# Products of the identity that nobody reads, put into the choice of blocks of a hybrid decoder step

**Trace summary.** The page is one execution under the profiler, slowest core; times in us unless marked ns, Lnnn a source line. Parts: engine busy times, 40 slices in busy tenths (PEclk is TensorE's granted clock), DMA queues, the critical chain, the costliest instruction groups (busy, mean ns, idle before and its releaser), DMA issues. The chain is left out here.

```text
span 1856.1 us, 23079 instructions
## 1 busy us (share of the span) xinstructions
PE 1701.3 (92%) x8230; PEld 1255.7 (68%) x8230; DVE 1058.1 (57%) x2049; ACT 634.2 (34%) x1145; POOL 136.5 (7%) x237
## 2 busy tenths in 40 slices
PE   6799999999999999997688795899999999959998
PEld 1587877877787778773576694444545545858886
DVE  0378766865686568655258666655555542843332
ACT  3424435332633263225151462333333332120010
POOL 3111110000000000000131000000000001100000
PEclk9799999999999999999689655999999997559999
DMA  8637675454545474545272101101001002424331
GB/s 277 204 108 232 219 247 193 158 188 174 199 156 191 168 198 157 199 170 175 60 214 86 38 22 39 44 20 34 12 6 29 1 1 60 140 101 132 126 125 58
DMA packets 142832, 230.27 MB, mean 124 GB/s; under 512 B 14502, under 2 KB 95559, under 8 KB 142278
## 3 DMA queue, kind: packets, MB, share of 16 engines
q1 hardware_dynamic: 114627, 160.72, 27.3%
q0 software_dynamic: 16560, 54.86, 8.1%
q10 hardware_dynamic: 11531, 13.22, 2.3%
HBM read 175.01 MB, written 56.15 MB: 125 GB/s over the span
## 5 line engine op out<-in xcount | busy, mean ns | idle before, releaser
L665 PE MATMUL ps<-h_hi,w_hi 128*128 128x512 f32 x832 | 338.2, 406 | 0.0
L667 PE MATMUL ps<-h_lo,w_hi 128*128 128x512 f32 x832 | 326.2, 392 | 0.0
L666 PE MATMUL ps<-h_hi,w_lo 128*128 128x512 f32 x832 | 325.7, 391 | 0.0
L2317 PE MATMUL ps<-pT,values 128*65 128x512 f32 x412 | 212.4, 598 | 0.0
L2381 ACT ACTIVATE pT<-ps 128x512 f32<-128x512 f32 x206 | 123.0, 597 | 259.6 <-PE ps L2304 158.8
L2462 DVE TENSOR_REDUCE part_max<-ps 128x1 f32<-128x512 f32 (+3 forms) x211 | 140.6, 676 | 111.9 <-PE ps L2339 52.8
L1056 DVE SCALAR_TENSOR_TENSOR c_acc<-c_u,par,c_acc 128x512 f32<-128x512 f32 x240 | 180.2, 751 | 7.0
L665 PEld LDWEIGHTS ps<-h_hi,w_hi 128*128 128x128 f32 x832 | 157.3, 189 | 36.0 <-issue 6.4
L667 PEld LDWEIGHTS ps<-h_lo,w_hi 128*128 128x128 f32 x832 | 157.0, 189 | 34.1
L666 PEld LDWEIGHTS ps<-h_hi,w_lo 128*128 128x128 f32 x832 | 157.5, 189 | 32.7 <-issue 2.9
L2965 PE MATMUL ps<-w_out_hi,y_hi 128*128 128x512 f32 (+1 forms) x272 | 107.9, 397 | 10.8 <-DVE w_out_lo L2985 10.8
(11 more groups left out here) (637 smaller groups left out, 2945.8 us busy)
## 6 DMA issues: line engine op xcount, KB each, us to landing
w_hi<-split_weights SPq DMA_DIRECT2D x78, 512.0 KB, 3.7
w_lo<-split_weights SPq DMA_DIRECT2D x78, 512.0 KB, 4.7
w_raw<-in_w_in SPq DMA_DIRECT2D x26, 512.0 KB, 4.6
split_weights<-w_hi POOLq DMA_DIRECT2D x26, 512.0 KB, 5.6
split_weights<-w_lo POOLq DMA_DIRECT2D x26, 512.0 KB, 6.4
x_in<-in_x_prompt SPq DMA_DIRECT2D x4, 2048.0 KB, 11.2
tm<-in_x_prompt SPq DMA_DIRECT2D x16, 512.0 KB, 4.5
out_y_prompt<-y_out SPq DMA_DIRECT2D x16, 512.0 KB, 2.8
```

The source lines that it names most:

```text
L665: m.matmul(out, w_hi[:, b, kk, :], hh[:, kk, :], start=(kk == 0), stop=False)
L666: m.matmul(out, w_lo[:, b, kk, :], hh[:, kk, :], start=False, stop=False)
L667: return m.matmul(out, w_hi[:, b, kk, :], hl[:, kk, :], start=False, stop=(kk == KT - 1))
L2317: m.matmul(k.ps[0:VW, 5 + b, :], k.va[:, t, b, :], pT[:, i % NPT].rearrange("p h q -> p (h q)"), start=first, stop=end).then_inc(z["pv_don ...
```

**Timings so far.**

| what | us |
| --- | --- |
| median of 2 runs (1855.62 to 1862.37) | 1858.99 |
| the profiled execution's own time | 1857.69 |
| its span in the trace | 1856.1 |
| TensorE busy (PE), 92% of the span | 1701.3 |
| weight loads (PEld), 68% | 1255.7 |
| VectorE busy (DVE), 57% | 1058.1 |
| ScalarE busy (ACT), 34% | 634.2 |

**Reference program.**

```python
s_c = jnp.einsum('nqhd,ncd->nqhc', q, kc).astype(jnp.float32) * scale
p_c = masked_softmax(s_c, cvalid[None, :, None, :])
o_c = jnp.einsum('nqhc,ncd->nqhd', p_c.astype(vc.dtype), vc)
...
p_sel = block_importance(p_c.sum(axis=2), ns)
...
_, idx = lax.top_k(score, n_sel)
```

**Modification.** A helper issues fp32 products of the 128 x 128 identity with itself into a part of PSUM bank 0 that nothing reads. TensorE runs 16 of them before the loop of steps, one after each piece of work (scores, transposes, values) in every step, and 8 more at the end of each of steps 1 to 4. Nothing waits for them but the work that follows on TensorE.

```diff
+def warm(k, m, bank, n):
+    for _ in range(n):
+        m.matmul(k.ps[:, bank, 2 * P:3 * P], k.ident[:, :], k.ident[:, :], start=True, stop=True)
...
+            warm(k, m, 0, 16)
             for s in range(NC + 4):
                 for step, b in ((scores, s - 1), (turn, s - 3), (values, s - 4)):
                     if 0 <= b < NC:
                         step(b)
+                        warm(k, m, 0, 1)
+                if 1 <= s <= 4:
+                    warm(k, m, 0, 8)
             pe.wait_ge(z["chosen"], 1)
```

**Forecast.** The prediction took half-clock TensorE to bound the choice of blocks. Savings of 3, 9.3 and 6.5 us less 3 us of delay gave about 16 us off some 1859 us; it predicted 1844 us, range 1835 to 1860.

**After the run.** New time over old: 0.9921, so faster.

The kernel takes 1844.85 us with the change (median of 2 runs, 1843.72 to 1845.97), beside 1858.99 us before: a ratio of 0.9921 with a 95% interval of 0.9902 to 0.994. Its profiled execution took 1843.72 us, with a span of 1842.1 us; the mean granted clock of TensorE rose from 0.914 to 0.937.

What follows compares the result with a forecast made beforehand.

Steps and rivals of the forecast that it cites:

- the 1892 us that the forecast named for a clock that stays at 0.50: Choice of blocks, strongest counter-case: clock stays at 0.50, some 140 added records of 0.236 us lie largely on the path.
- What bounds the stage: Choice of blocks: TensorE at half clock paces rounds of 4.75 us; VectorE idles 1.08 us, its own round taking 3.67 us.
- That sixteen products ahead raise the clock: Before the first scores: the first sixteen 128-column products raise TensorE to 2.4 GHz, as 254-column ones had done by 924 us.
- That the additions in the steps hold it: Steps of the choice: the added products there keep the raised clock, giving TensorE rounds of about 3.2 us.
- The sum: Saving in the choice: 3 + 9.3 + 6.5 - 3 = about 16 us.
- the first four steps: Start of the choice, each step longer by 16 records: an estimated 3 us saved over the four.
- The other terms: Choice: first scores some 3 us later; 6 rounds saving 1.55 us each, 6 late rounds saving 1.08 us each.
- the ranking: Stage behind the choice, ahead of the attention: it leaves TensorE idle, so nothing was credited to the attention.

**Why the prediction was right.**

The forecast was 1844 us, in a range of 1835 to 1860 us; 1844.85 us was measured. The main cause of the gain is TensorE's clock during the choice of blocks. The choice takes 16 blocks of queries in rounds of scores, transposes and products with the values (an fp32 product is two records in the trace). TensorE's own records set the pace of that stage at a granted clock of 0.50, that is 1.2 GHz; with the added products it is 1.00, 2.4 GHz, from the run ahead of the scores until after the last of them, and the stage takes 74.0 us instead of 85.2 us. That it is the clock, and not the order of the work or a TensorE kept busy, is shown by one run: with the same products at the same places streaming 8 columns instead of 128, the clock stayed at 0.50 and the kernel took 1887.06 us. That is also near the 1892 us that the forecast named for a clock that stays at 0.50.

- **What bounds the stage.** The claim was that TensorE paces the rounds of 4.75 us and VectorE waits. It held: with records of about half the length, early rounds took 3.28 us with TensorE still busy through all of them (forecast 3.2), and late ones 3.60 us with VectorE no longer waiting (forecast 3.67).
- **That sixteen products ahead raise the clock.** It held, in every run that had them at 128 columns: the clock rose while they ran. Whether the 8 products in each of the first steps would have raised it without them was not run. The forecast read it from a place in the trace before where products of 254 columns had raised it. The Trainium skill, "TensorE: Matmul & The Clock Gate", section "What's actually happening", has the default state throttled and activity releasing it, with two rates, 1.2 and 2.4 GHz. The trace agrees on the two rates. The page speaks of how busy TensorE has been; but here it was busy without a gap from 1055 to 1120 us of the kernel before, and the clock stayed at 0.50. The measurement decides: in this stage a TensorE that the profile shows busy throughout did not get the higher rate.
- **That the additions in the steps hold it.** This was stated without a row. It held, and with the 16 ahead both kinds are needed: with the single products left out the clock fell, in the traced run, two steps after the last of the 8, and the kernel took 1857.81 us; with the 8 of the first four steps left out it fell while the pipeline filled and the kernel took 1878.24 us. The 16 ahead alone gave 1859.41 us beside 1860.41 us before, no gain clear of noise.
- **The sum.** About 16 us were forecast for the choice, and 11.2 us were measured there. The step that was mis-sized is the first four steps: 3 us saved were forecast, without a working, and 1.7 us were lost. The forecast's own figures would have given a loss: four rounds at 4.75 us are 19.0 us, and four at 3.2 us with 16 records of 0.122 us in each are 20.6 us. The real steps were other than full rounds on both sides. From the first scores to the fifth the kernel before takes 1058.45 - 1044.54 = 13.9 us, because the scores of blocks 0 and 1 run back to back and those of block 2 follow at 1048.48; with 18 to 22 added records in each step it is 1063.45 - 1047.85 = 15.6 us. The other terms held: the first scores came 5.1 us after the start of the stage instead of 2.8, so 2.3 us later (forecast 3); the seven rounds from block 4 to 11 gained 33.27 - 23.00 = 10.3 us and the four from 11 to 15 gained 19.01 - 14.14 = 4.9 us (forecast together 15.8, measured 15.1). -2.3 - 1.7 + 10.3 + 4.9 is the 11.2 us.
- **What made up for it.** That the total came so near to the forecast is in part luck. It still came to 14 us because the stages after the choice took 3.9 us less in the traced execution (720.1 us instead of 724.0 us), most of it in the attention, where the clock rose earlier and did not dip in the stretches where it had dipped before. The forecast credited nothing there, and that was right as far as the ranking goes: the clock is back at 0.50 when the attention starts, and its first score product comes 21.2 us after the chosen blocks, where it was 21.0 us before. Whether the change shortens the attention is open: a second trace of it showed 720.0 us for the later stages, but the kernel with 8-column products and a slow choice took 720.1 us there.

**What to carry to other kernels.**

Where the profile shows TensorE busy through a stage at a granted clock of 0.50, price the stage at the other level before reworking its arithmetic: here eight records of scores fell from 2.07 to 1.15 us. Products that nobody reads can buy that clock, but here it had to be raised, kept over the waits of a filling pipeline and kept among the work. Of the parts of the change that were run, the 16 ahead alone, the single ones alone and the 16 with either of the other two, the best gained 2.6 us by its median (1860.41 to 1857.81) and the worst cost 17.0 us (1861.25 to 1878.24): where the clock stayed at 0.50, six added records lengthened a round from 4.75 to 6.14 us. Count the first rounds of a pipeline one by one instead of taking them as steady ones: the sum for the stage was 16 us, and 4.7 us of it were wrong there.

**What the runs showed of the hardware.**

- The clock fell although TensorE had hardly waited. With the single products left out, a round of 2.57 us without a gap ran at 1.00; the next, with 3.52 us busy of 4.09, read 0.83, and the one after it 0.50 at 4.75 us busy of 4.75. The Trainium skill, "TensorE: Matmul & The Clock Gate", section "HAM oscillation — how this bites in real kernels", puts such falls down to idle gaps of TensorE. The fall with the 16 ahead alone came in such a gap, a wait of 2.94 us. This one did not: TensorE was without work for only 0.57 us of that round and for none of the two around it, so the measurement decides that here the clock fell without a long wait.
- At half clock a record of 8 columns is hardly cheaper than one of 128. Six of them lengthened a round from 4.75 to 5.94 us, 0.20 us each; six of 128 columns lengthened it to 6.14 us, 0.23 us each. So the narrow products cost nearly the price of the wide ones, and only with the wide ones was the clock at 1.00.
- The same program fell to half clock in most executions but not in all, by its times: without the single products eight of ten runs lay at 1856.94 to 1859.95 us and two at 1844.56 and 1848.8 us. With the single products all six executions of the change lay at 1842.23 to 1850.16 us.
